# The order of tiles and of the first two weight slices in a fused MLP

## The edit

The order of the first two slices changes. Before, slice 0 goes over all tiles but the last, then slice 1 does, then the last tile gets both. After, every tile gets slice 0 and slice 1 in a row. The order of slices 2 to 7 stays, and so do the places of the two steps of the last tile.

```diff
             def mlp(l, tiles, qs, next_l, qmod, first=()):
-                seq = [(e_, tl) for e_ in range(2) for tl in tiles[:-1]] + [(e_, tiles[-1]) for e_ in range(2)]
+                seq = [(e_, tl) for tl in tiles for e_ in range(2)]
                 seq += [(e_, tl) for e_ in range(2, 8) for tl in tiles]
```

## The program it belongs to

```python
for l in range(DEPTH):
    hx = modulate(rms_norm(x, norm1_g[l]), sh1, sc1)
    out_x, out_c = even_mixer(...) if l % 2 == 0 else conformer_conv(...)
    x = x + g1 * out_x
    x = x + g2 * sq_relu_mlp(modulate(rms_norm(x, norm2_g[l]), sh2, sc2), mlp_w1[l], mlp_w2[l])
    if upd_ctx:
        xc = xc + g1c * out_c
        xc = xc + g2c * sq_relu_mlp(modulate(rms_norm(xc, norm2_g[l]), sh2c, sc2c), mlp_w1[l], mlp_w2[l])
return rms_norm(x, final_g)

def sq_relu_mlp(h, w1, w2):
    return jnp.square(jax.nn.relu(h @ w1)) @ w2
```

## The kernel as it stood

| what | value |
|---|---|
| median of 3 runs | 3167.34 us (3161.73 to 3167.56) |
| profiled execution: its time, and the span of its slowest core | 3168.62 us, 3167.0 us |
| TensorE matmuls busy | 2982.2 us (94%) |
| VectorE, ScalarE, GpSimd busy | 1822.0, 1218.9, 475.5 us |
| chain that ended last | TensorE 88%, DMA 4%, VectorE 3%, ScalarE 2%, issue 2% |
| MLP matmuls `ps<-hid,wr` (`s2`) | 4608, 368 ns each by mean |

### One profiled run, no edit

One profiled execution on the slowest core, in us unless ns is written; L12 is line 12 of the kernel. 1 busy time (PEld: TensorE's weight loads), 2 busy tenths in 40 slices (PEclk: granted clock), 3 DMA queues, 4 the chain that ended last, 5 costly groups with the idle time before them and its releaser, 6 DMA issues.

```text
span 3167.0 us, 50270 instructions; the slowest of 8 cores (3150.3 to 3167.0 us)
## 1 busy us (share of the span) xinstructions
PE 2982.2 (94%) x18160; PEld 1403.1 (44%) x18160; DVE 1822.0 (58%) x2695; ACT 1218.9 (38%) x1923; POOL 475.5 (15%) x438
## 2 busy tenths in 40 slices
PE   2899999999999887999999999999999988999997
PEld 1334545554554333555554334444444433444443
DVE  0554556566655666666666554656564565656666
ACT  3567511111565544111117776111127456321113
POOL 2201400000331213000004105000005022200000
PEclk8899999999999988999999999999999999999998
DMA  9913335442245743435422021453622483132202
GB/s 202 156 23 41 50 46 79 69 63 45 40 93 116 148 83 60 76 59 78 71 31 42 14 41 27 70 85 59 93 41 58 114 159 70 27 54 45 37 14 106
DMA packets 210767, 220.65 MB, mean 70 GB/s; under 512 B 12896, under 2 KB 183392, under 8 KB 210528
## 3 DMA queue, kind: packets, MB, share of 16 engines
q0 software_dynamic: 143136, 147.97, 32.3%
q1 hardware_dynamic: 67392, 69.47, 8.3%
HBM read 347.96 MB, written 17.40 MB: 115 GB/s over the span
## 4 chain that ended last, share of the span: by engine, by line
PE 88%; DMA 4%; DVE 3%; ACT 2%; issue 2%; SPq 0%; another core or an unknown queue 0%; POOL 0%; DVEq 0%; ACTq 0%; POOLq 0%
PE ps L247 88%; DMA wr<-w_mod 2%; DMA wr<-w_in 1%; DVE yb L247 1%; ACT P L247 1%; DMA g<-gscratch 1%; ACT H L247 1%; DVE outb L247 0%; DVE X L247 0%; ACT L247 0%; SPq L247 0%; DMA gscratch<-gst 0%; ACT yb L247 0%; DVE ybf L247 0%; ACT RST L247 0%
## 5 line engine op out<-in xcount | busy, mean ns | idle before, releaser
L247 PE MATMUL ps<-H,wr 128*128 128x512 bf16 (+1 forms) x6624 | 1401.8, 369 | 40.1 <-ACT H L247 22.2
L247 DVE SCALAR_TENSOR_TENSOR X<-ps,MODV,X 128x512 f32<-128x512 f32 (+1 forms) x1296 | 899.2, 718 | 203.9 <-PE ps L247 142.4
L247 PEld LDWEIGHTS ps<-H,wr 128*128 128x128 bf16 x6624 | 644.4, 98 | 750.7 <-issue 67.1
L247 PE MATMUL ps<-hid,wr 128*128 128x512 bf16 (+1 forms) x4608 | 966.3, 368 | 0.0
L247 ACT ACTIVATE RB<-ps 128x512 f32<-128x512 f32 (+1 forms) x648 | 370.0, 573 | 1401.0 <-PE ps L247 1373.7
L247 DVE TENSOR_TENSOR hid<-RB 128x512 bf16<-128x512 f32 (+1 forms) x576 | 391.5, 681 | 644.5 <-ACT RB L247 643.9
L247 PEld LDWEIGHTS ps<-hid,wr 128*128 128x128 bf16 x4608 | 451.1, 98 | 490.3 <-issue 2.2
L247 POOL TENSOR_TENSOR TMP<-X,RST 128x512 f32<-128x512 f32 (+1 forms) x272 | 338.7, 1269 | 473.2 <-ACT RST L247 327.2
L247 ACT ACTIVATE H<-TMP,AB 128x512 bf16<-128x512 f32 (+1 forms) x296 | 222.3, 773 | 96.0 <-POOL TMP L247 76.7
L247 POOL DMA_DIRECT2D wr<-w x64 | 52.8, 825 | 1117.5 <-PE ps L247 1116.8
L247 ACT ACTIVATE P<-ps 128x512 bf16<-128x512 f32 x320 | 166.0, 603 | 61.1 <-PE ps L247 61.0
(11 more groups left out here) (81 smaller groups left out, 1398.6 us busy)
## 6 DMA issues: line engine op xcount, KB each, us to landing
wr<-w POOLq DMA_DIRECT2D x64, 1024.0 KB, 10.5
wr<-w_mod POOLq DMA_DIRECT2D x48, 1024.0 KB, 11.3
g<-gscratch SPq DMA_DIRECT2D x256, 135.0 KB, 3.2
wh<-pw POOLq DMA_DIRECT2D x22, 512.0 KB, 8.8
X<-xT SPq DMA_DIRECT2D x4, 2048.0 KB, 27.0
wr<-pw POOLq DMA_DIRECT2D x8, 1024.0 KB, 9.5
gscratch<-gst SPq DMA_DIRECT2D x64, 128.0 KB, 1.8
outT<-outb SPq DMA_DIRECT2D x4, 2048.0 KB, 7.1
```

What stands on the lines that cost most here:

```text
L247: ins = getattr(e, it[1])(*it[2], **it[3])
```

## Measured

New time over old: 0.9975, so close to no change.

The changed kernel took 3158.91 us (median of 18 runs) beside 3165.32 us for the kernel before in the same sessions. The ratio, taken over undisturbed runs as all ratios here are, is 0.9975 with a 95% interval of 0.9965 to 0.9986: faster by 0.25%, some 8 us (0.0025 x 3165). The forecast was 17.9 us.

The account below looks back on a forecast made before the run. TensorE was taken as full through most of the MLP, idle only where odd layers' mixers end: 27.9 + 7.9 = 35.8 us. Half credited, 17.9, gave 3167.3 - 17.9 = 3149.4; predicted 3149 us, range 3126 to 3175.

Parts of the forecast that it names:

- nothing could be won elsewhere: Layers 0 and 2, and most of the MLP: TensorE is full there, so nothing was counted.
- The term for layer 1: End of layer 1's convolution mixer: gaps of 7.73 and 4.01 us plus 16.2 idle, 27.9 us together, half credited.
- slabs might come late: Layer 1's full weight ring: slice 1 asks for two pairs of slots; it, or pw2 and modulation slabs, come late; unsized.
- The term for layer 3: End of layer 3's convolution mixer: gaps of 4.30 and 3.62 us, 7.9 together, half credited as gain from early steps.
- The prediction's doubt: Weight ring in odd layers: slice 1 wants two pairs of slots while pw2 uses them; late weights hold the MLP queue.
- the two transfers that the prediction took for released by TensorE: Layer 1: a w_mod transfer at 1174.55 and an MLP one at 1202.18, read as signs of a full ring.
- The way to end slower: Slice 1 blocks both odd layers' queues; four layers each wait about 4 us more, some 16: 3183 us; slower 0.20.

## Review

### Why the prediction was right in direction and wrong in size

**The main cause of the outcome.** Some 8 us came where 17.9 were forecast, because the new order gains in layer 1 and loses in layer 3, where the prediction had a gain in both. Layer 1's convolution mixer with the first two slices behind it takes 453.0 us where it took 468.5, 15.4 less; the same part of layer 3 takes 4.7 more (409.3 and 404.7). With the new order in layer 1 alone that part was again 453.0 us, and the kernel ran at 0.9958 of its time before (interval 0.9940 to 0.9977); the full change, which has layer 3's loss as well, at 0.9975 (0.9965 to 0.9986). With it in layer 3 alone, layer 3 lost 5.0 us.

**Where the idle time was.** The prediction read 27.9 us of gaps at the end of layer 1's mixer and 7.9 us in layer 3, and said that nothing could be won elsewhere: right. Layer 2 and all slices from 2 on moved by 0.2 us at most, and the beginning with layer 0 moved by 0.7 us within a scatter of some 6 us between cores.

**The term for layer 1.** Half of 27.9 us, 14.0, was credited; 15.4 came. The half was right by luck rather than by its reason. The waits for the convolution and for normalised tiles fell by 21.7 us on the core that was read (35.1 to 13.4), and 9.2 us of new waits for w_mod slabs, the weights of the next layer's modulation, took part of that back. Besides, two things moved of which the prediction said nothing. TensorE's granted clock at the mixer's end went from 0.87 to 0.98. And the LayerNorm of the convolution, for which TensorE waits, got shorter: its passes on VectorE took 58.8 us in sum where they took 76.2, because fewer of them ran beside GpSimd's work on the next norm. In the two gaps of 7.73 and 4.01 us five such passes took 1.75 to 1.79 us, where 0.69 is their length without GpSimd, which is some 5 us of the 11.7 (an estimate from these rows). So that steps of slice 1 fill idle time is shown by their places in the trace; how much of the 15.4 us they give, and how much the shorter LayerNorm and the clock, is not. The prediction did say that slabs might come late when slice 1's weights hold the slots, and that is what the trace shows. Yet by the marks in the trace it isn't what limits the layer: with the slabs asked for two slices later, layer 1's part fell to 447.2 us and the rest of the layer rose to 386.1, together 833.3 where they had been 833.7.

**The term for layer 3 is the step that failed.** The prediction credited half of 7.9 us there as a gain; layer 3 lost 4.7 us instead, and 5.0 with the new order in layer 3 alone (409.7 us beside 404.7). The filler was counted as free, because TensorE was idle. It was idle because it waited for the mixer's chain, and that chain needs TensorE again a few microseconds later. The order on TensorE is fixed when the program is built, so whatever stands in front is run first: half a step, one slice on one tile through w1 or w2, holds it for 7 us. In the changed kernel three such halves stand almost in a row in front of the convolution (from 2601 to 2624 us on core 4), where the kernel before has one. With the early steps the last convolution ended 10.5 us later (280.7 us into this part, beside 270.1), and the last tile's norm, which the rest waits for, 5.6 us later (353.3 and 347.7). Cutting the matmuls of layer 3's slices 0 and 1 to 64 of their 512 columns brought 6.8 of the 10.5 us back; cutting their VectorE work alone brought 0.1; cutting both brought all of it (269.6 us). So TensorE's time is the larger share, and VectorE's hides behind it. GpSimd's disturbance of the LayerNorm grew in layer 3 as well (58.7 us of passes where there were 53.8), but the delay does not need it: with both kinds of work cut short the passes still took 58.3 us, and the delay was gone.

**The slots.** The prediction's doubt was that slice 1's weights would take slots of the weight ring from those of pw2, the convolution module's last projection. Asking for them early with the old order of steps cost 12.4 us, so the doubt names a real price. But it isn't the cause of the loss: with two slices of pw2 kept out of the ring, so that nothing was displaced, the new order was still 6.9 us slower in layer 3 than the old one (417.1 and 410.2). Of the two transfers that the prediction took for released by TensorE, the one at 1202.18 shows no wait of its own: it went out right behind a transfer of pw2 that TensorE had released. The way to end slower that the prediction gave, all gaps left open and 4 us more of transfers in each layer, did not happen: most of layer 1's gaps closed.

**The sum.** Foreseen: 14.0 + 4.0 = 17.9 us with the rounding of the terms. By the marks in the trace it was 15.4 - 4.7 = 10.7, less the 0.7 us of the uncertain beginning and with 0.2 of layer 2, 10.2 as a mean of the cores; the timed ratio gives about 8 for the slowest core.

**What stays open.** How the 10.5 us delay of the convolution becomes 5.6 us at the last tile's norm and 5.0 at the end is seen in the traces, not tested. Each kernel that loads layer 3's weights at other times was laid out anew by the scheduler, so the 5.0 us can't be split into a share of the steps and a share of the slots. That the slots have some share is likely. Under the new order tile 2's projection through pw2 needs two slices loaded in its middle, and its second half ends 12.7 us behind its first (288.4 and 275.7 us), where 6.9 us lay between them before (262.8 and 255.9). The early steps' time does not explain that: 12.3 us lay between them with slice 1's weights asked for early under the old order, and 11.7 under the new order with the steps' work cut short on both engines.

### What to carry to other kernels

Idle time of an engine that waits for a chain is not free to fill when the chain comes back to that engine: price a filler by how long it holds the engine, and every other engine that the chain uses, against the length of the gap. Then ask which event ends the stage (here the last tile's norm) and whether the filler moves that event; the sum of the gaps is only an upper bound. When one order is applied to several stages, measure it stage by stage: one layer gave 15.4 us and another took 4.7, and a single time hides both.

### What the runs showed of the hardware that was not expected

A LayerNorm pass of VectorE (`yb`, two inputs in SBUF) takes 0.69 us by itself and more than twice that while GpSimd runs the next norm's passes. In the kernel before, over all layers with a convolution and all eight cores, none of the 886 passes without a GpSimd pass beside them took more than 0.70 us; of the 266 with one (over 0.2 us of overlap), 221 took more than 1.2. In layer 3 the new order puts the norm of tile 1 onto the LayerNorm of tile 2. With the new order in layer 3 alone, GpSimd's timeline and then VectorE's (core 4):

```profile
...
2661.69 3.52 POOL L247 TENSOR_TENSOR TMP<-X,RST 128x512 f32<-128x512 f32 x2 [0.72 <-ACT H L247]
...
```

```profile
...
2662.31 1.77 DVE L247 TENSOR_TENSOR yb<-yb,mean 128x512 f32<-128x512 f32 x1
2664.19 1.56 DVE L247 TENSOR_TENSOR yb<-yb,var 128x512 f32<-128x512 f32 x1
2665.68 0.68 DVE L247 TENSOR_TENSOR yb<-yb,mean 128x512 f32<-128x512 f32 x1
2666.46 0.69 DVE L247 TENSOR_TENSOR yb<-yb,var 128x512 f32<-128x512 f32 x1
...
```

GpSimd's two passes end at 2665.2; the LayerNorm passes beside them take 1.77 and 1.56 us, the two behind them 0.68 and 0.69. What this is worth in the kernel's time no run here took apart. The Trainium skill, "SBUF — State Buffer", section "Who interferes with whom", states that a VectorE instruction with two SBUF inputs contends with a GpSimd instruction that reads SBUF, and that the order of issue decides which of the two waits; the trace agrees with the first, with 0.9 to 1.1 us added to a pass, and the second no run here tests.

The granted clock followed the gaps: 0.87 as a mean over the 175 us with 35 us of idle time in layer 1, a mixture of its two levels of 1.2 and 2.4 GHz, and 0.98 once half of them were filled. What a wait costs behind itself shows in layer 3 of the kernel before (core 4; the clock is the third figure from the end). Behind a wait of 3.62 us TensorE starts 25 matmuls at 2700.62, and they take 8.39 us; 32 of the same shape take 7.07 us from 2708.85 on:

```profile
2700.60:2709.00 8.40, 8.38 (x26) 3.21 (x27) 4.52 (x8) 4.36 (x7) 0.00 (x0) 0.65 0.00 0
2708.90:2715.70 6.80, 6.80 (x33) 3.08 (x32) 6.59 (x11) 2.22 (x3) 0.00 (x0) 1.00 0.00 1
```

So a gap that is filled can also save time behind it; how much of the 15.4 us that is was not measured apart.
